# Score tiles of an HGRN2 mixer as two column-half matmuls of 64 keys and 64 queries

## The chip, the core and the metric

The kernel runs on one core of one Trainium2 chip. The metric is the device time of one execution in microseconds (us); the figure for a kernel is the median of its runs.

## The reference

One layer for 128 context tokens and 128 latent tokens, model width 1024, all in float32. Its token mixer has a gated linear recurrence (HGRN2) in both directions with 8 heads of 128 channels; what matters here is its inside-the-sequence part:

```python
b = jnp.cumsum(log_f, axis=3)
diff = b[:, :, :, :, None, :] - b[:, :, :, None, :, :]
decay = jnp.exp(jnp.where(mask, diff, -jnp.inf))
scores = jnp.einsum('bnhtd,bnhtsd,bnhsd->bnhts', q, decay, k)
o_intra = jnp.einsum('bnhts,bnhse->bnhte', scores, v)
```

Each pair of a query t and a key s has a score that contains the product of the forget gates between them, per channel, forward for s before t and backward for s after t; the diagonal has both directions. Around it stand projections of the input (1024 to 8192 columns in all), a depthwise convolution branch, gates, an output projection, and then a mixture of 64 experts (top 8, weights of 3 MB each) with one shared expert.

## The kernel before

**Scores by levels.** The kernel does not scan. A pair (s, t) of different tokens belongs to the level of the highest bit in which s and t differ: masks `((s ^ t) >> level) == 1` for levels 0 to 6 are disjoint and, with the diagonal, cover all 128 x 128 pairs. For level L the keys and queries are held premultiplied with the gates up to the border of their block of 2^L tokens. The tile `k_mix` takes from each block pair the forward keys of the lower half and the backward keys of the upper half (two copies on ScalarE, `mix_keys`, L827), and `query_mix` (L454) reads the fitting queries from two tensors through one strided access pattern. One matmul of 128 keys and 128 queries then makes all scores of a level for one head and sequence, and many others that the mask throws away. There are 16 (head, sequence) pairs, `at_` in the code. Level -1 is the diagonal, from the sum of both keys, `k_sum`.

**Groups and phases.** `scores(level, groups)` (L1771) makes four `at_` per group into one of two PSUM banks (4 and 5, in turn), 4 groups a level. A group waits until the group two before it has been copied out (`sc_used`). VectorE's `score_tiles` (L1157) copies a group into `att`: the diagonal by a multiply with the identity (L1164), a level by `copy_predicated` under its mask (L1166).

**The order around it** is written out by hand (L1813 to L1849). For each level, TensorE does quarters 0, 1 and 2 of a projection (`quarter`, L1751; v0, v1, og0, og1, ga0, ga1, gb0, gb1 for levels -1 to 6), then the scores of groups 0 and 1, quarter 3, and the scores of groups 2 and 3. Each such run of two groups is called a phase here. A projection's weights are split into a high and a low part so that three fast passes give float32 precision: ScalarE makes the high part (L770), VectorE the low part (L1083), and a quarter waits for its low part. VectorE's order in a level is: low parts 0 and 1 of the next projection, copies of groups 0 and 1, low part 2, copies of groups 2 and 3, four multiplies that carry keys and queries to the next level (L1213 to L1216), one for the gate products (L1221), low part 3, and some work of the convolution and of the output gate (L1190, L1234 to L1247). The next level's scores wait for those multiplies and for `mix_keys`.

**After the levels** TensorE does three quarters of the convolution's projection (L1706), the heads' outputs from `att` (L1864 to L1867), transposes and the final states (L1889), which ScalarE copies out (L902). SyncE stores them (L573) and behind that in its queue issues the loads of the experts' weights (L570, later L627) and of the output projection. L1742 to L1746 are the projections after the heads.

**Records.** In the profile one f32 matmul stands as two weight loads (LDWEIGHTS, engine PEld) and two MATMULs, here called records; the 112 matmuls of L1782 are 224 records. The shape 128*128 is rows * columns of the array that are used; an output of 64 partitions uses one half of its columns (128*64), one of 32 a quarter (128*32). L1907 (router shift), L2161 (experts' down projection, two experts side by side) and L1798 (part of u1's bias) are such.

Of the kernel before, what the change touches and what calls it, by code (L numbers as in the profile page):

```python
# [10 lines left out]
U32 = mybir.dt.uint32  # L11
AX = mybir.AxisListType.X

P = 128
# [14 lines left out]
LEVELS = 7  # L29
# [103 lines left out]
def build(nc, A, outs):  # L133
    y_prompt, y_sample, new_state = outs
    ctx = ExitStack()
    with ctx:
# [16 lines left out]
        qk = at("qk", 112, [P, 4, 16 * P])  # L153
# [35 lines left out]
        k_mix = at("k_mix", 197, [P, 16 * P])  # L189
        k_sum = at("k_sum", 197, [P, 16 * P])  # L190
# [260 lines left out]

            eng.wait_ge(proj_ready, fill_no[name, j] + 1)

        def query_mix(level, g):  # L454


            m = 1 << level
            base = qk[:, 0, g * P:(g + 1) * P]
            dims = [list(base.ap[0]), [2 * m, P // (2 * m)], [16 * P + m, 2]]
            if m > 1:  # L460
                dims.append([1, m])
            return bass.AP(base.tensor, base.offset, dims)
# [574 lines left out]
        def _(dve):  # L1037
            own = Own(dve, own_dve)
            V = nc.vector
# [117 lines left out]
            def score_tiles(level, groups=range(4)):  # L1157
                for g in groups:
                    n = 4 * (level + 1) + g
                    dve.wait_ge(sc_ready, n + 1)  # L1160
                    src = bank[4 + n % 2][:, :].rearrange("p (a t) -> p a t", a=4)
                    dst = att[:, 4 * g:4 * g + 4, :]
                    if level < 0:
                        V.tensor_tensor(dst, src, ident.unsqueeze(1).broadcast_to([P, 4, P]), ALU.mult).then_inc(sc_used, 1)  # L1164
                    else:
                        V.copy_predicated(dst, mask_of[level].bitcast(U32), src).then_inc(sc_used, 1)  # L1166

# [461 lines left out]
        def _(pe):  # L1629
# [141 lines left out]
            def scores(level, groups):  # L1771

                for g in groups:
                    n = 4 * (level + 1) + g
                    if n >= 2:
                        pe.wait_ge(sc_used, n - 1)
                    for i in range(4):
                        out, at_ = bank[4 + n % 2][:, i * P:(i + 1) * P], 4 * g + i
                        if level < 0:
                            ins = mm(out, k_sum[:, at_ * P:(at_ + 1) * P], qk[:, 1, at_ * P:(at_ + 1) * P], start=True, stop=True)  # L1780
                        else:
                            ins = mm(out, k_mix[:, at_ * P:(at_ + 1) * P], query_mix(level, at_), start=True, stop=True)  # L1782
                    ins.then_inc(sc_ready, 1)

            def ada_within_u1(q, k):
# [535 lines left out]
```

## Time and profile before

| What | Value |
|---|---|
| median of 3 runs | 847.51 us (847.36 to 848.35) |
| profiled execution | span of 846.6 us; its own time is not given apart |
| TensorE busy | 795.1 us (94%), 5234 records |
| weight loads busy | 543.4 us (64%) |
| VectorE busy | 381.6 us (45%) |
| ScalarE busy | 236.0 us (28%) |
| loads from memory | 284.71 MB, mean 336 GB/s |
| score matmuls (L1780 and L1782) | 32 and 224 records |

The span runs from the first to the last instruction of the profiled execution. Busy time of TensorE overlaps from record to record, since a record is still on its way through the array when the next one starts; so a run of records is timed from start to start, or by the chain, which does not count twice. A row of a view gives start, busy time, engine, line, operation, output<-inputs, shapes and count, and in brackets the idle time ahead with what ended it.

### The profile page before, as it was taken

Reading aid. Unit: us, or ns where it says so; the run is one execution under the profiler, and the core shown is the slowest. Engines: PE = TensorE matmul, PEld = TensorE weight load, DVE = VectorE, ACT = ScalarE, POOL = GpSimd, SP = SyncE. Lnnn points to the kernel's source line nnn. Section 1 sums busy time; section 2 is a strip of 40 time slices with the busy share of each in tenths; the row PEclk is TensorE's granted clock in tenths of the full one; section 3 lists DMA queues with packets and bytes.
Section 4 is the critical chain, followed back from the end, with each engine's and each line's share of the span. In section 5 each row is a group of like instructions: output and inputs, shape, how many; then the busy total and the mean of one; then the engine's idle time right before and its main releaser. Section 6 shows DMA issues by size and latency. Waiting matters only on the chain.

```text
span 846.6 us, 12875 instructions
## 1 busy us (share of the span) xinstructions
PE 795.1 (94%) x5234; PEld 543.4 (64%) x5234; DVE 381.6 (45%) x773; ACT 236.0 (28%) x400; POOL 20.9 (2%) x22
## 2 busy tenths in 40 slices
PE   4999999999999999999999999699999999799974
PEld 1779897999999999855355455254555745355212
DVE  1176999879987664673333222021221211122114
ACT  2163747244354443231112111021111111011002
POOL 1000010000000100200000000000000000000000
PEclk9999999999999999999999999799999999999988
DMA  8999897423524399889999999999999999999995
GB/s 320 387 377 338 285 341 259 169 101 105 195 101 138 112 324 366 325 344 392 366 418 419 414 419 416 418 416 420 413 419 408 416 416 416 416 417 419 415 414 198
DMA packets 81221, 284.71 MB, mean 336 GB/s; under 512 B 5256, under 2 KB 12040, under 8 KB 64520
## 3 DMA queue, kind: packets, MB, share of 16 engines
q1 hardware_dynamic: 80664, 282.55, 85.7%
q10 hardware_dynamic: 496, 1.30, 0.4%
q8 instruction: 43, 0.70, 0.3%
q14 instruction: 18, 0.15, 0.0%
HBM read 280.67 MB, written 3.16 MB: 335 GB/s over the span
## 4 chain that ended last, share of the span: by engine, by line
PE 61%; SPq 20%; DMA 11%; DVE 3%; issue 2%; ACT 2%; POOL 0%; DVEq 0%; POOLq 0%
SPq L627 17%; PE bank L2105 12%; PE bank L2161 6%; PE bank L1720 6%; PE bank L1722 6%; PE bank L1725 6%; DMA chunk<-in_w_expert_down 5%; PE bank L1989 3%; PE bank L1782 3%; PE bank L2012 3%; PE bank L1706 3%; PE bank L1764 3%; DMA chunk<-in_w_expert_gate_up 2%; PE bank L1667 2%; DMA ring<-in_w_out 2%
## 5 line engine op out<-in xcount | busy, mean ns | idle before, releaser
L2105 PE MATMUL bank<-chunk,xg 128*64 128x512 f32 (+2 forms) x1024 | 201.4, 621 | 19.6 <-DMA chunk<-in_w_expert_gate_up 19.3
L2105 PEld LDWEIGHTS bank<-chunk,xg 128*64 128x64 f32 (+2 forms) x1024 | 62.6, 130 | 152.2 <-issue 135.8
L2161 PE MATMUL bank<-chunk,act_t 128*64 128x512 f32 (+2 forms) x480 | 97.4, 613 | 2.1 <-DMA chunk<-in_w_expert_down 2.1
L1519 DVE SCALAR_TENSOR_TENSOR act_r<-bank,w_slot,sil 128x256 f32<-128x256 f32 x26 | 12.6, 484 | 181.4 <-ACT sil L988 181.4
L1531 DVE TENSOR_TENSOR y_lo<-bank,y_hi 128x512 fp32r<-128x512 f32 x52 | 35.9, 691 | 73.7 <-ACT y_hi L1001 73.7
L988 ACT ACTIVATE sil<-bank 128x256 f32<-128x256 f32 x26 | 10.0, 384 | 210.2 <-PE bank L2105 210.2
L1083 DVE TENSOR_TENSOR ring_lo<-ring,ring_hi 128x1024 fp32r<-128x1024 f32 x44 | 52.9, 1220 | 23.6 <-ACT ring_hi L770 23.4
L2161 PEld LDWEIGHTS bank<-chunk,act_t 128*64 128x64 f32 (+2 forms) x480 | 30.0, 129 | 48.7 <-issue 47.9
L1001 ACT ACTIVATE y_hi<-bank 128x512 fp32r<-128x512 f32 x52 | 30.9, 597 | 102.0 <-PE bank L2161 98.0
L1143 DVE SCALAR_TENSOR_TENSOR conv<-upad,dw,conv 128x256 f32<-128x256 f32 x120 | 52.8, 512 | 0.0
L770 ACT ACTIVATE ring_hi<-ring 128x1024 fp32r<-128x1024 f32 x44 | 44.4, 1054 | 27.4 <-PE bank L1746 12.6
L1989 PE MATMUL bank<-sel_p,h_hi 128*128 128x256 f32 x192 | 48.5, 294 | 0.0
L1989 PE MATMUL bank<-sel_p,h_lo 128*128 128x256 f32 x192 | 46.9, 282 | 0.0
L2012 PE MATMUL bank<-y_hi,sel_t 128*128 128x512 f32 x104 | 44.8, 431 | 1.4 <-DVE y_lo L1531 1.4
L1448 DVE COPY xg<-bank 128x512 f32<-128x512 f32 x26 | 17.9, 690 | 54.5 <-PE bank L1989 54.5
L2012 PE MATMUL bank<-y_lo,sel_t 128*128 128x512 f32 x104 | 40.9, 394 | 0.0
L1083 DVE TENSOR_TENSOR w_lo<-ring,w_hi 128x1024 fp32r<-128x1024 f32 x28 | 33.1, 1219 | 10.3 <-ACT w_hi L770 10.3
L1989 PEld LDWEIGHTS bank<-sel_p,h_hi 128*128 128x128 f32 x192 | 36.5, 190 | 0.4
L1989 PEld LDWEIGHTS bank<-sel_p,h_lo 128*128 128x128 f32 x192 | 36.7, 191 | 0.0
L2012 PEld LDWEIGHTS bank<-y_hi,sel_t 128*128 128x128 f32 x104 | 19.5, 187 | 24.0 <-issue 18.2
L1720 PE MATMUL bank<-h_hi,w_hi 128*128 128x256 f32 x224 | 32.4, 287 | 1.4 <-issue 1.4
L1720 PEld LDWEIGHTS bank<-h_hi,w_hi 128*128 128x128 f32 x224 | 28.8, 191 | 7.6 <-issue 4.8
(316 smaller groups left out, 1201.5 us busy)
## 6 DMA issues: line engine op xcount, KB each, us to landing
chunk<-in_w_expert_gate_up SPq DMA_DIRECT2D x128, 1024.0 KB, 20.9
chunk<-in_w_expert_down SPq DMA_DIRECT2D x63, 1024.0 KB, 22.5
ring<-in_w_in SPq DMA_DIRECT2D x16, 2048.0 KB, 10.1
ring<-in_w_ada SPq DMA_DIRECT2D x12, 2048.0 KB, 8.8
ring<-in_w_proj_hgrn SPq DMA_DIRECT2D x2, 2048.0 KB, 8.0
ring<-in_w_out SPq DMA_DIRECT2D x2, 2048.0 KB, 14.0
ring<-in_w_proj_conv SPq DMA_DIRECT2D x1, 2048.0 KB, 7.8
chunk<-in_w_shared_gate_up SPq DMA_DIRECT2D x2, 1024.0 KB, 23.5
```

The lines of the kernel that those rows point to most:

```text
L627: sp.dma_start(dst, src).then_inc(s_chunk[place], 16)
L770: nc.scalar.activation(part_hi(n, q), tile_of(split[n])[:, :, q * P:(q + 1) * P], ACT.Copy).then_inc(w_hi_done, 1)
L1083: V.tensor_tensor(part_lo(n, q), tile_of(split[n])[:, :, q * P:(q + 1) * P], part_hi(n, q).bitcast(F32), ALU.subtract).then_inc(w_lo_done, 1)
L1143: ins = V.scalar_tensor_tensor(dst, src, tap, dst, ALU.mult, ALU.add)
L1531: V.tensor_tensor(y_lo[h][:, :], bank[(3 - b, 2 + b)[h]][:, :], y_hi[h][:, :].bitcast(F32), ALU.subtract).then_inc(y_ready, 1)
L1720: mm(out, part_hi(n, q)[:, k, :], h1_hi[:, k, :], start=(k == 0), stop=False)
L1722: mm(out, part_lo(n, q)[:, k, :], h1_hi[:, k, :], start=False, stop=False)
L1725: ins = mm(out, part_hi(n, q)[:, k, :], h1_lo[:, k, :], start=False, stop=(k == KD - 1))
L1989: ins = mm(bank[part % 2][:, c * 2 * P:(c + 1) * 2 * P], src[:, s, k, :], sel_p[:, s, :], start=(n == 0), stop=(n == 3))
L2012: ins = mm(y_acc[s][h][:, :], sel_t[b][:, s * P:(s + 1) * P], part[h][:, :], start=(first and part is y_hi), stop=(last and part is y_lo))
L2105: ins = mm(bank[2 + b][row:row + width, :], xg[:, k, c:c + width], w[:, k % 4, :], start=(k == 0), stop=(k == KD - 1))
L2161: ins = mm(out[row:row + width, :], act_t[:, c, row:row + width], w[:, c, h * 512:(h + 1) * 512], start=(c == 0), stop=(c == 1))
```

## The change

Each score matmul of 128 keys and 128 queries becomes two of 64 keys and 64 queries. For the diagonal and levels 0 to 5 these are the two blocks on the diagonal of the tile (keys and queries 0 to 63, and 64 to 127), for level 6 the two blocks off it. The block of keys b writes PSUM partitions 64b to 64b + 63. The rest of the bank is not written; therefore the diagonal is no longer multiplied by the identity but copied under it.

```diff
--- before.py
+++ after.py
@@ -451,12 +451,14 @@
 
             eng.wait_ge(proj_ready, fill_no[name, j] + 1)
 
-        def query_mix(level, g):
+        def query_mix(level, g, b):
 
 
             m = 1 << level
-            base = qk[:, 0, g * P:(g + 1) * P]
-            dims = [list(base.ap[0]), [2 * m, P // (2 * m)], [16 * P + m, 2]]
+            if level == LEVELS - 1:
+                return qk[:, 1 - b, g * P + m * (1 - b):g * P + m * (2 - b)]
+            base = qk[:, 0, g * P + 64 * b:g * P + 64 * (b + 1)]
+            dims = [list(base.ap[0]), [2 * m, 64 // (2 * m)], [16 * P + m, 2]]
             if m > 1:
                 dims.append([1, m])
             return bass.AP(base.tensor, base.offset, dims)
@@ -1161,7 +1163,7 @@
                     src = bank[4 + n % 2][:, :].rearrange("p (a t) -> p a t", a=4)
                     dst = att[:, 4 * g:4 * g + 4, :]
                     if level < 0:
-                        V.tensor_tensor(dst, src, ident.unsqueeze(1).broadcast_to([P, 4, P]), ALU.mult).then_inc(sc_used, 1)
+                        V.copy_predicated(dst, ident.unsqueeze(1).broadcast_to([P, 4, P]).bitcast(U32), src).then_inc(sc_used, 1)
                     else:
                         V.copy_predicated(dst, mask_of[level].bitcast(U32), src).then_inc(sc_used, 1)
 
@@ -1775,11 +1777,15 @@
                     if n >= 2:
                         pe.wait_ge(sc_used, n - 1)
                     for i in range(4):
-                        out, at_ = bank[4 + n % 2][:, i * P:(i + 1) * P], 4 * g + i
-                        if level < 0:
-                            ins = mm(out, k_sum[:, at_ * P:(at_ + 1) * P], qk[:, 1, at_ * P:(at_ + 1) * P], start=True, stop=True)
-                        else:
-                            ins = mm(out, k_mix[:, at_ * P:(at_ + 1) * P], query_mix(level, at_), start=True, stop=True)
+                        at_ = 4 * g + i
+                        for b in range(2):
+                            keys = slice(at_ * P + 64 * b, at_ * P + 64 * (b + 1))
+                            col = i * P + 64 * (1 - b if level == LEVELS - 1 else b)
+                            out = bank[4 + n % 2][64 * b:64 * (b + 1), col:col + 64]
+                            if level < 0:
+                                ins = mm(out, k_sum[:, keys], qk[:, 1, keys], start=True, stop=True)
+                            else:
+                                ins = mm(out, k_mix[:, keys], query_mix(level, at_, b), start=True, stop=True)
                     ins.then_inc(sc_ready, 1)
 
             def ada_within_u1(q, k):
```

## Rows read from the trace of the kernel before

**Rows 1.** The page, part 2: the span in 40 slices of 21.2 us.
```profile
PE   4999999999999999999999999699999999799974
...
DVE  1176999879987664673333222021221211122114
...
GB/s 320 387 377 338 285 341 259 169 101 105 195 101 138 112 324 366 325 344 392 366 418 419 414 419 416 418 416 420 413 419 408 416 416 416 416 417 419 415 414 198
```

**Rows 2.** The chain that ended last, 299 to 345 us: start, us, what.
```profile
300.37 1.96 ACT s_new L902 x4
...
302.34 0.38 SPq L573
...
319.77 17.34 DMA ring<-in_w_out
```

**Rows 3.** The chain, 150 to 175, 186 to 197 and 203 to 213 us: score groups.
```profile
154.61 1.79 PE bank L1780 x16
...
171.42 2.67 PE bank L1782 x16
...
188.25 2.16 PE bank L1782 x16
...
193.28 1.93 PE bank L1782 x16
...
205.62 1.79 PE bank L1782 x16
...
210.28 1.79 PE bank L1782 x16
```

**Rows 4.** PE's timeline at 312 us, and line L1907: narrow matmuls between wide ones.
```profile
312.27 0.40 PE L1746 MATMUL bank<-o_lo,ring_hi 128*128 128x256 f32 x2
312.60 1.09 PE L1907 MATMUL bank<-mod,w_r 128*64 128x2 f32 x16
313.63 0.97 PE L1742 MATMUL bank<-o_hi,ring_hi 128*128 128x256 f32 x6
...
314.44 0.88 PE L1744 MATMUL bank<-o_hi,ring_lo 128*128 128x256 f32 x6
...
L1907 PE MATMUL bank<-mod,w_r x16: 197/198/218, 312.6 to 313.5; 128*64 128x2 f32 x16
```

**Rows 5.** Groups by line and shape, 230 to 420 us: a wide f32 matmul of 512 columns.
```profile
L1941 PE MATMUL bank<-shift_row,diag_inv 128*128 128x512 f32 x8 | 3.7, 601 | 0.5 <-ACT diag_inv L968 0.5
```

**Rows 6.** Timeline, 400.3 to 401.7 us: two column halves side by side.
```profile
399.96 2.31 PE L2161 MATMUL bank<-chunk,act_t 128*64 128x512 f32 x10
400.39 0.14 PEld L2161 LDWEIGHTS bank<-chunk,act_t 128*64 128x64 f32 x2 [0.29 <-issue]
```

**Rows 7.** Timeline, 43.3 to 45.2 us: four column quarters side by side.
```profile
43.74 0.16 PEld L1798 LDWEIGHTS bank<-ring,shift_pad 128*32 128x32 f32 x8 [0.33 <-issue]
43.74 1.92 PE L1798 MATMUL bank<-ring,shift_pad 128*32 128x512 f32 x16
```

**Rows 8.** Stretches of levels 2 and 4: PE, PEld, DVE, ACT, POOL busy; clock, DMA.
```profile
206.20:221.30 15.10, 15.10 (x130) 15.10 (x130) 14.63 (x18) 6.83 (x9) 0.00 (x0) 1.00 0.41 140
...
236.60:252.10 15.50, 15.50 (x132) 15.45 (x131) 15.00 (x21) 6.87 (x9) 0.00 (x0) 1.00 0.38 137
```

**Rows 9.** Lines L1164 and L1166: the evacuations; duration min/median/max in ns.
```profile
L1164 DVE TENSOR_TENSOR att<-bank,consts x4: 691/692/692, 155.6 to 161.1; 128x512 f32<-128x512 f32 x4
...
L1166 DVE COPY_PREDICATED att<-consts,bank x28: 726/742/759, 172.8 to 273.1; 128x512 f32<-128x512 uint32 x28
```

**Rows 10.** DVE's timeline, 187 to 213 us.
```profile
187.83 3.65 DVE L1083 TENSOR_TENSOR ring_lo<-ring,ring_hi 128x1024 fp32r<-128x1024 f32 x3
...
208.46 1.37 DVE L1166 COPY_PREDICATED att<-consts,bank 128x512 f32<-128x512 uint32 x2
```

**Rows 11.** DVE's and PE's timelines, 277 to 284 us.
```profile
277.08 1.22 DVE L1216 TENSOR_TENSOR qk<-qk,fg 128x1024 f32<-128x1024 f32 x1
...
283.22 0.61 PE L1864 MATMUL bank<-v_tok,att 128*128 128x128 f32 x4
```

## The prediction

> **What bounds the kernel now.** I read the page's slices first. TensorE is busy in nearly every slice, VectorE is high only up to slice 12, and the bandwidth has two levels: about 100 to 195 GB/s in most slices from 148 to 296 us, and 410 to 420 GB/s from 430 us to the end [rows 1]. So there are two regimes, and the scores (154 to 273 us) lie in the first, where TensorE is the bound. Whether time won there reaches the end is read from the chain: it goes through the projections and scores to the final states copied by ScalarE at 300.4 us; their store at 302.3 us is the gate behind which SyncE queues the expert loads, and a weight load behind those lands 17 us after its issue [rows 2]. From there the loads set the pace. Their starting gate is a result of TensorE's stretch, so an advance at 290 us moves the gate, and all behind it, by the same amount. I found nothing in the load phase that is tied to a fixed time.
>
> **The scores now.** One f32 matmul shows as two records, so a phase (two groups, 8 heads and sequences) has 16. There are two phases in each of 8 levels. On the chain a phase takes 1.79 us, 0.112 us a record; level 0, whose moving operand steps between two tensors at every column, takes 2.67, and level 1's two take 2.16 and 1.93 [rows 3]. Sum: 12 x 1.79 + 2 x 2.67 + 4.09 = 30.9 us, all of it on the path.
>
> **Part 1, the split matmuls.** A phase gets 32 records instead of 16, each with 64 columns of weights and 64 moving. What does one cost? The nearest row is 16 records with 64 weight columns and 2 moving, all in one column half: (1.09 - 0.20) / 15 = 0.059 us each [rows 4]. That is half of 0.112, so alone, one after the other, they win nothing: 32 x 0.059 = 1.89. All depends on whether the two blocks, which write partitions 0 to 63 and 64 to 127, run side by side. The kernel has such work already. A 128x512 f32 record on the whole array costs (3.7 - 0.6) / 7 = 0.44 us [rows 5]. Ten records on two column halves took 2.31 us: (2.31 - 0.59) / 4 = 0.43 for a pair, so the second is free, and their two weight loads of 0.137 us lie within 0.14 us [rows 6]. With four column quarters a round of four also costs (1.92 - 0.6) / 3 = 0.44, and eight loads start within 0.05 us [rows 7]. So both loads and matmuls of different column parts overlap. I take 0.059 us for a pair: 16 pairs, 0.94 us a phase. For level 0 I take half of 2.67, 1.33 a phase; its bounds are 0.94 (the odd steps cost nothing with half the columns) and 2.67 (the two strided streams take turns).
>
> The Trainium skill (TensorE: Matmul & The Clock Gate, Part 3) says that a weight load overlaps a running matmul only where the row groups differ; here they are the same, and by that rule a pair would cost load plus matmul and the phase would win nothing. The trace disagrees already before the change: PEld and PE are both busy for all of 15.10 us [rows 8].
>
> **Part 2, the borders.** Each phase now stands between matmuls of the full array. At 312 us such a border can be read: the last wide record starts at 312.39, so the narrow ones could start at 312.51 and start at 312.60: 0.1 us in. The last narrow one starts at 313.49, the wide ones at 313.63 and their first six take 0.97 instead of 0.88 us: 0.14 + 0.09 = 0.23 us out [rows 4]. Together 0.33 us a phase, 16 x 0.33 = 5.3 us. Bounds: 0 (nothing extra with both operands ready) and 0.6 (twice the row). I take the row itself, which is the same kind of border.
>
> The Trainium skill (TensorEngine Tiling, Key Properties) speaks against this change here: changing the tiling mode drains the engine, and the scores would do that 32 times. The row at 312 us agrees and gives it a size; without a drain the sum would be 5.3 us better.
>
> New sum: 14 x 0.94 + 2 x 1.33 + 5.3 = 21.1 us. TensorE is relieved of 30.9 - 21.1 = 9.8 us.
>
> **Part 3, what is late next.** VectorE. In level 2 it was busy for 14.63 of 15.10 us and in level 4 for 15.00 of 15.50 [rows 8]. TensorE would need 2 x (1.79 - 0.94 - 0.33) = 1.04 us less, 14.1 and 14.5, so it waits for VectorE by about 0.55 us in each. A third place is level 1: TensorE comes to the last quarter of og0 at 188.25 + 2.16 = 190.4 us, and the low part of that quarter is the first of three made from 187.83, ready at 189.0 [rows 3, 10], a slack of 1.4. By then TensorE has gained two phases of level -1 (2 x 0.52), two of level 0 (2 x 1.01) and one of level 1 (0.89), 3.95 us; VectorE's chain hangs on the phase before, and has gained 2.05. 3.95 - 2.05 - 1.4 = 0.5 us of wait. Last, a group is now made in 0.47 us and an evacuation lasts 0.73 to 0.76 [rows 9], so the pair of banks is freed more slowly than filled; across the loop I allow 0.6 us. Together 2.2 us. Bounds: 0.5 (if the borders cost more, TensorE comes later and waits less) and 4 (if they cost nothing). Where the wait goes in level 2: the second phase waits for the evacuation of the first, whose first copy starts at 208.46 and ends 1 us before TensorE wants the bank at 210.28 [rows 3, 10].
>
> **Part 4, the diagonal.** Four evacuations change from a multiply of 0.692 us to a predicated copy of 0.742 [rows 9]: 0.2 us, beside TensorE's next quarter, as VectorE was waiting there. If that cover were gone, it would cost 0.2. The 128 added matmuls come in TensorE's own stream; no DMA, no wait and no other engine's order changes, and level 6 computes the same blocks it keeps now. **After the scores** TensorE has 10 us of convolution projection before the heads, which need VectorE's last query update: it ended at 278.3 against 283.2 [rows 11], so a lead of TensorE over VectorE of up to 4.9 us is absorbed. TensorE's advance therefore arrives whole.
>
> **Sum:** 9.8 - 2.2 = 7.6 us, rounded to 7.5. The profiled span is 846.6 us, 0.9 below the median of 847.51; I expect a span of 839.1 and a median of 840.0.
>
> **Rival 1, pairs don't overlap here (slower).** All side-by-side rows have 512 moving columns; with 64 the four instructions of a pair must be issued every 0.059 us, and the densest steady run in the trace is two instructions in 0.059 us [rows 4]. If that is the ceiling, or loads take turns, a phase costs 1.89 + 0.33 = 2.22 us: 12 x 0.43 + (4.44 - 4.09) + 2 x (2.67 + 0.33 - 2.67) = 6.2 us longer, 853.7. It decides from a pair above 0.091 us, where 16 pairs and the border equal 1.79. For it: no row shows four in 0.059. Against: rows 7, where eight loads start within 0.05 us, so issue alone is fast when they are queued. Nor would it win if a load could not run under a matmul: a pair would cost 0.059 + 0.056 = 0.115, a phase 16 x 0.115 + 0.33 = 2.17, the end 853; rows 8 speak against that, and it has 0.01 of the chance. Chance 0.09 in all. It is also the case in which the change doesn't do what it says.
>
> **Rival 2, partial overlap or dear borders.** A pair at 0.075, level 0's streams taking turns, or a border of 0.5 us: each alone takes 2.5 to 4 us from the gross 9.8, of which less waiting for VectorE gives back about 1. Times 841.7 to 846. Chance 0.20.
>
> **Rival 3, the gain doesn't arrive.** If the load phase were held by something other than the gate at 302.3 us, the time stays at 847.5. Against: rows 2. Chance 0.04.
>
> **Rival 4, cheaper than read.** Borders of 0.15 us and a pair of 0.056: gross 13, but VectorE takes 4 of it back: 838.5. VectorE sets a floor here. It is the low end of my case, not a case apart.
>
> **Numbers.** My case has 0.67 and gives 840.0; with rivals 2 and 4 the range 837.5 to 845.5 holds 0.8, and leaves out rivals 1 and 3 and the worst of rival 2. Faster or slower counts from 0.2% (1.7 us), about what a measurement of this kernel can tell from no change: faster 0.87, same 0.04, slower 0.09.
>
> **What would show it.** Right: 512 score records in place of 256, a phase of about 1.3 us from its start to the next quarter's, two MATMULs of different halves starting within 0.01 us, TensorE idle before og0's last quarter and in levels 2 and 4, released by VectorE, of some 2 us in all; the store of the states at about 295 us. Wrong: a phase at 1.8 us or more (rival 1), no TensorE wait at all with a phase of 1.5 (rival 2), or the store at 295 and the end unmoved (rival 3).

## The result, and the profile after

The changed kernel takes 841.64 us (median of 4 runs, 839.54 to 844.55), the kernel before, run beside it, 847.93 (4 runs, 847.36 to 848.54): ratio 0.9923, interval 0.9899 to 0.9946. A second measurement (the last experiment below) gave 840.12 against 847.84, ratio 0.9917 [0.9891, 0.9944]. It is faster, by 6.3 and 7.7 us, where 7.5 were forecast; the range held both.

| What | Before | After |
|---|---|---|
| profiled execution's time | not given | 841.7 us |
| its span | 846.6 us | 839.6 us |
| TensorE busy, records | 795.1 us, 5234 | 787.4 us, 5490 |
| score records | 32 and 224 | 64 and 448 |
| last column stage of the scores' stretch starts | 272.86 us | 264.60 us |
| heads start | 283.22 us | 275.32 us |
| store of the states | 302.34 us | 294.53 us |

First the page of the kernel after, parts 1 and 2, against [rows 1]:

```profile
PE 787.4 (94%) x5490; PEld 532.3 (63%) x5490; DVE 379.8 (45%) x773; ACT 236.3 (28%) x400; POOL 21.9 (3%) x22
...
DVE  1176999889998664662233221112212111122114
...
GB/s 319 387 383 331 286 337 266 188 101 140 163 111 222 75 345 407 310 315 353 419 418 418 415 418 418 414 419 419 413 418 410 414 418 417 414 418 418 416 413 199
```

The two regimes are the same ones. VectorE's slices 9 to 13 (170 to 275 us) have gone from 79987 to 89998: what TensorE gave up made VectorE denser.

TensorE's timeline after, level 2 (start, us, operation); the counterpart of [rows 3], where a phase of this level took 1.79 us of the chain:

```profile
200.86 1.12 PE L1727 MATMUL bank<-h_lo,ring_hi 128*128 128x256 f32 x8
201.91 1.15 PE L1788 MATMUL bank<-qk,k_mix 128*64 128x64 f32 x32
202.99 1.22 PE L1722 MATMUL bank<-h_hi,ring_hi 128*128 128x256 f32 x8
204.04 1.12 PE L1724 MATMUL bank<-h_hi,ring_lo 128*128 128x256 f32 x8
...
206.19 1.31 PE L1788 MATMUL bank<-qk,k_mix 128*64 128x64 f32 x32
```

In the single records of the first phase (154.51 us) the two halves of a pair start 6 to 7 ns apart, the second pair follows the first after 0.106 us and the others after 0.058 each. That gives the border. Eight wide records go on 0.12 us apart, so the scores could have started at 200.86 + 8 x 0.12 = 201.82; they start 0.09 later. The first pair takes 0.05 more than the others. The last one is through 0.106 + 15 x 0.058 = 0.98 after 201.91, at 202.89, and the wide ones start at 202.99, 0.10 later. Their first eight take 1.05 us to the next start in place of 0.96, 0.09 more. Together 0.33 us, and a phase with its borders is 0.09 + 1.08 + 0.09 = 1.26 us.

Level 0, whose moving operand steps between two tensors at every column, in the same view:

```profile
170.29 1.56 PE L1788 MATMUL bank<-qk,k_mix 128*64 128x64 f32 x32
171.78 1.22 PE L1766 MATMUL bank<-ring_hi,h_hi 128*128 128x256 f32 x8
```

In the single records a pair there follows the one before it after 0.085 us (before the change a record after 0.167).

Start to start (scores to the next projection record) all 16 phases took 29.67 us before and 19.31 after. Of those 19.31, 1.21 us are more than the free length: of the 14 phases outside level 0, which are 1.08 us long where nothing holds them, level 1's two are longer by 0.76 and 0.08, one in each of levels 2 and 3 by 0.17, one in level 5 by 0.03. The second phases of levels 2 and 3 also start late, by 0.13 and 0.22. Together 1.56 us. Of this 0.10 is no wait: in level 1 the pairs follow each other after 0.060 to 0.069 us without a gap. The rest, some 1.45 us, is TensorE waiting for VectorE (the 0.03 in level 5 is too short to have a releaser in the view). The largest and the two in levels 2 and 3, from the waits of the same profile (engine, tile, line <- releaser: us, times, longest) and TensorE's timeline at 187 us:

```profile
PE bank L1722 <- DVE ring_lo L1085: 0.7, 1, 0.7
...
PEld bank L1788 <- DVE att L1168: 0.6, 2, 0.3
```
```profile
185.23 1.19 PE L1788 MATMUL bank<-qk,k_mix 128*64 128x64 f32 x32
187.07 1.22 PE L1722 MATMUL bank<-h_hi,ring_hi 128*128 128x256 f32 x8 [0.66 <-DVE ring_lo L1085]
```

So gross 8.3 + 1.45 = 9.8 us, and 8.3 at the end of the scores.

**From there to the end.** The advance over the kernel before, read on TensorE where the scores of each level start: 0.96 us at level 0, 3.0 at level 1, then 3.6, 4.3, 5.0, 6.0 and 7.1 at level 6; 8.26 at the start of the last column stage (L1708), 7.90 at the first of the heads, 7.81 at the store of the states. Two losses stand behind that. One is the 0.36 us on the way to the heads: before, they started 10.36 us after L1706's first record, now 10.72 after L1708's. SyncE's timeline and the DMA issues of the kernel after (output<-input, KB, us to landing):

```profile
263.62 0.37 SPq L547 DMA_DIRECT2D ring<-in_w_proj_hgrn  x1
264.20 0.87 SPq L560 DMA_DIRECT2D s<-in_state_hgrn  x1
```
```profile
s<-in_state_hgrn SPq DMA_DIRECT2D x1, 0.5 KB, 10.9
```

The heads add a part from the carried state `s`, whose load is issued only when TensorE has passed gb1's last quarter (264.2 us) and lands 10.9 us later, at 275.1. The heads start at 275.32 (before: at 283.22 [rows 11], with the load landing at 282.7). The last score phase lies behind that quarter, so its gain doesn't move the load.

The second loss is at the gather of the tokens for the experts, 357 to 363 us. Windows of the kernel after (busy PE, PEld, DVE, ACT, POOL; granted clock; DMA share; GB/s), and TensorE's timeline there, first after and then before:

```profile
356.00:358.00 2.00, 1.69 (x17) 1.49 (x17) 1.92 (x5) 0.15 (x1) 0.00 (x0) 1.00 1.01 426
358.00:360.00 2.00, 2.00 (x12) 2.00 (x12) 2.00 (x3) 0.00 (x0) 0.00 (x0) 0.54 0.99 414
360.00:362.00 2.00, 2.00 (x13) 2.00 (x12) 1.83 (x6) 0.00 (x0) 0.00 (x0) 0.60 1.05 426
```
```profile
357.60 3.33 PE L2036 MATMUL bank<-sel_p,h_hi 128*128 128x256 f32 x16 [0.31 <-DVE sel_p L1373]
...
365.39 2.18 PE L2030 MATMUL bank<-sel_p,h_hi 128*128 128x256 f32 x16 [0.31 <-DVE sel_p L1371]
```

The granted clock is 0.54 and 0.60 there, near the lower level of 1.2 GHz, and the first sixteen records take 3.33 us; in the kernel before, the same sixteen (L2030) took 2.18 at a clock of 1.00. The advance falls from 7.8 to 6.9 us, and 7.0 are left in the spans (846.6 - 839.6). Whether the change has a part in this is asked below.

### The profile page after: what moved, and what is told of

Same layout as the page of the kernel before. It is cut to its first block, busy times and chain, and to the rows that moved or that the text cites. A ratio compares the mean times of both kernels' runs of the same rounds, so it can differ in the third digit from the quotient of the medians.

```text
span 839.6 us, 13387 instructions
## 1 busy us (share of the span) xinstructions
PE 787.4 (94%) x5490; PEld 532.3 (63%) x5490; DVE 379.8 (45%) x773; ACT 236.3 (28%) x400; POOL 21.9 (3%) x22
## 4 chain that ended last, share of the span: by engine, by line
PE 56%; SPq 20%; DMA 14%; DVE 5%; issue 3%; ACT 2%; POOL 0%; DVEq 0%; POOLq 0%; ACTq 0%
SPq L629 15%; PE bank L2111 11%; PE bank L2167 6%; DMA chunk<-in_w_expert_gate_up 5%; PE bank L1722 5%; DMA chunk<-in_w_expert_down 5%; PE bank L1724 5%; PE bank L1727 5%; PE bank L1995 4%; PE bank L2018 3%; PE bank L1708 3%; PE bank L1766 3%; PE bank L1669 2%; DMA ring<-in_w_out 2%; DMA ring<-in_w_ada 2%
## 5 line engine op out<-in xcount | busy, mean ns | idle before, releaser
L2167 PE MATMUL bank<-chunk,act_t 128*64 128x512 f32 (+2 forms) x480 | 95.7, 597 | 1.7 <-DMA chunk<-in_w_expert_down 1.5
L772 ACT ACTIVATE ring_hi<-ring 128x1024 fp32r<-128x1024 f32 x44 | 44.4, 1054 | 27.6 <-PE bank L1748 12.6
L1085 DVE TENSOR_TENSOR w_lo<-ring,w_hi 128x1024 fp32r<-128x1024 f32 x28 | 33.1, 1218 | 10.3 <-ACT w_hi L772 10.3
## 6 DMA issues: line engine op xcount, KB each, us to landing
ring<-in_w_out SPq DMA_DIRECT2D x2, 2048.0 KB, 14.1
```

What stands on the lines that cost most here:

```text
L772: nc.scalar.activation(part_hi(n, q), tile_of(split[n])[:, :, q * P:(q + 1) * P], ACT.Copy).then_inc(w_hi_done, 1)
L1085: V.tensor_tensor(part_lo(n, q), tile_of(split[n])[:, :, q * P:(q + 1) * P], part_hi(n, q).bitcast(F32), ALU.subtract).then_inc(w_lo_done, 1)
L2167: ins = mm(out[row:row + width, :], act_t[:, c, row:row + width], w[:, c, h * 512:(h + 1) * 512], start=(c == 0), stop=(c == 1))
```

## The experiments

The theory: two column halves run side by side at 0.058 us a pair; what the change saves on TensorE is that, less borders and less waits for VectorE, and it reaches the end through the gate at the store. The rivals: other parts of the edit do it, or it is the smaller matmul and not the side-by-side; the border is something else than the change of width.

**1. The halves not side by side, within a group.** The two loops are exchanged, so that a group's lower half comes first, then its upper half.

```diff
-                    for i in range(4):
-                        at_ = 4 * g + i
-                        for b in range(2):
+                    for b in range(2):
+                        for i in range(4):
+                            at_ = 4 * g + i
```

> The changed kernel with its two loops swapped: in a group all four matmuls of the lower column half come first, then all four of the upper half, so that neighbours share a column half. Same matmuls, same borders. My theory (the gain is the side-by-side run of two column halves): a record costs 0.059 us alone, a phase 32 x 0.059 + 0.25 = 2.1 us in place of 1.2, above the 1.79 of the kernel before; 16 phases are 14 us longer than in the changed kernel, less 1 to 2 us of VectorE waits that vanish: 852.5 to 855 us, slower than the kernel before. Rival (the gain is the smaller amount of work, order is nothing): 841.6.

Measured: 845.29 us (7 runs, 843.35 to 846.73) against 848.42 (16 runs), ratio 0.9955 [0.9935, 0.9975]. TensorE's timeline of this run:

```profile
154.48 1.54 PE L1786 MATMUL bank<-qk,k_sum 128*64 128x64 f32 x32
155.95 1.22 PE L1766 MATMUL bank<-w_hi,h_hi 128*128 128x256 f32 x8
```

The total is 7 us under what was expected. Start to start 1.47 us, between the 1.08 of the changed kernel and the 2 us expected: a miss. In the single records the first of the upper half starts 0.288 us after the first of the lower, when the lower has started 5 of its 8. So the upper half begins while three records of the lower are still to come: the halves overlap over 3 of 8 even in this order. That gave a sharper form of the theory: each column half works through its own records in order, and runs ahead of the program's order by 3 records.

**2. The halves not side by side, over a whole phase.** Both groups' lower halves, then both upper halves; the same matmuls and borders.

```diff
-                for g in groups:
-                    n = 4 * (level + 1) + g
-                    if n >= 2:
-                        pe.wait_ge(sc_used, n - 1)
-                    for i in range(4):
-                        at_ = 4 * g + i
-                        for b in range(2):
+                for b in range(2):
+                    for g in groups:
+                        n = 4 * (level + 1) + g
+                        if n >= 2 and b == 0:
+                            pe.wait_ge(sc_used, n - 1)
+                        for i in range(4):
+                            at_ = 4 * g + i
...
-                    ins.then_inc(sc_ready, 1)
+                        if b:
+                            ins.then_inc(sc_ready, 1)
```

> The changed kernel with the lower column halves of both groups of a phase first and then all the upper ones, so that no two neighbouring score matmuls are of different halves but at one place in the phase. The same 512 score matmuls, the same borders. Theory (each column half has its own queue, which runs only a few records ahead of the program's order: in the run with halves in turn within a group the other half started 5 records of 0.058 us early): 32 records at 0.058 us, less some 5 that overlap at the one change of half, and 0.2 to 0.25 of borders: a phase of 1.75 to 1.95 us against 1.08 to 1.15 in the changed kernel; 14 phases of 0.7 to 0.85 more, 10 to 12 us, total 850 to 853 us, above the kernel before. Rival (the halves run apart whatever the order): phase at 1.1 to 1.5 as with halves in turn within a group, total 842 to 845 us.

Measured: 851.02 us (10 runs, 850.59 to 853.91) against 848.73 (17 runs), ratio 1.0027 [1.0014, 1.0039]: slower than before the change. The timeline:

```profile
154.46 1.90 PE L1786 MATMUL bank<-qk,k_sum 128*64 128x64 f32 x32
156.29 1.22 PE L1766 MATMUL bank<-w_hi,h_hi 128*128 128x256 f32 x8
```

Start to start 1.83 us. The upper half's first record stands 0.753 us after the lower's, when 13 of 16 have started: again 3 ahead. (32 - 3) x 0.058 + 0.15 = 1.83. The signal that the first group is ready also comes later in this run, but TensorE waits for nothing in its scores' stretch (150 to 275 us), so the longer phase is its own. With the order alone exchanged, 9 to 11 us are lost: the gain is the side-by-side and nothing else in the edit, and Rival 1 of the prediction is what happens without it.

**3. The diagonal's copy alone.** The kernel before, with only the predicated copy in place of the multiply.

```diff
-                        V.tensor_tensor(dst, src, ident.unsqueeze(1).broadcast_to([P, 4, P]), ALU.mult).then_inc(sc_used, 1)
+                        V.copy_predicated(dst, ident.unsqueeze(1).broadcast_to([P, 4, P]).bitcast(U32), src).then_inc(sc_used, 1)
```

> The kernel before with the diagonal alone copied under the identity as mask, in place of the multiply. Theory: four instructions 0.05 us longer each, beside TensorE's quarter: within 0.2 us of the kernel before, 847.9. Rival (the copy's longer hold on the banks delays TensorE): 0.2 us or more later at the start of the second phase of the diagonal.

Measured: 849.55 us (10 runs, one of them of 2784 us; the nine others 847.16 to 852.94, their median 848.98) against 848.42, ratio without that one 1.0016 [0.9999, 1.0033]. The copies take 0.738 us in place of 0.692 (line L1164 of this run, ns min/median/max):

```profile
L1164 DVE COPY_PREDICATED att<-consts,bank x4: 729/738/756, 155.6 to 161.1; 128x512 f32<-128x512 uint32 x4
```

TensorE's last column stage starts at 272.84 us against 272.86, and every instruction of TensorE between 60 and 301 us is within 0.03 us of its place before. No cost up to there. The ratio's interval holds 1; what this execution took longer lies behind 301 us, where its clock fell (experiment 10).

**4. The price of a border.** One more matmul between the two groups of each phase, of 2 moving columns, once 128 columns of weights wide (two more borders, narrow to wide and back), once 64 wide (none). Each of the two kernels was run once, so the traces decide here and not the totals.

```diff
+                    if g % 2:
+                        mm(bank[4 + n % 2][:, 0:2], (k_sum if level < 0 else k_mix)[:, 0:P], qk[:, 1, 0:2], start=True, stop=True)
```

In the second run the output is the bank's lower 64 partitions and the weights are `[:, 0:64]`.

> The changed kernel with one extra matmul between the two groups of every phase, 128 weight columns (the full array) and 2 moving columns, written over at once by the group behind it. Theory of the border (leaving and entering the column-half mode costs 0.25 to 0.33 us a pair of borders): the phase grows by 2 x 0.112 for the records and 0.25 to 0.33 for two more borders, 0.47 to 0.55 us; 16 phases 7.5 to 8.8, less what VectorE's waits give back: 847 to 849. Rival (no cost in a change of mode, only the 0.22 of the records): phase plus 0.22, 844 to 845.

> The same with an extra matmul of 64 weight columns in the lower half and 2 moving columns: no change of mode. Theory: the phase grows by 2 x 0.059 = 0.12 us at most, 16 phases 1.9 us less VectorE's part: 842.5 to 843.5. The difference to the wide one is the border's price: 0.35 to 0.44 us a phase, of which 0.11 is the wider weights.

Measured: 845.91 and 842.34 us, the first 1.1 us under its range, the second 0.2. TensorE's timeline at like places, first of the wide one, then of the narrow one:

```profile
203.98 0.69 PE L1790 MATMUL bank<-qk,k_mix 128*64 128x64 f32 x16
204.59 0.39 PE L1780 MATMUL bank<-qk,k_mix 128*128 128x2 f32 x2
204.91 0.69 PE L1790 MATMUL bank<-qk,k_mix 128*64 128x64 f32 x16
205.52 1.22 PE L1722 MATMUL bank<-h_hi,ring_hi 128*128 128x256 f32 x8
```
```profile
202.32 0.69 PE L1790 MATMUL bank<-qk,k_mix 128*64 128x64 f32 x16
...
202.84 0.27 PE L1790 MATMUL bank<-qk,k_mix 128*64 128x64 f32 x1
202.86 0.20 PE L1780 MATMUL bank<-qk,k_mix 128*64 128x2 f32 x1
202.92 0.66 PE L1790 MATMUL bank<-qk,k_mix 128*64 128x64 f32 x15
203.51 1.22 PE L1722 MATMUL bank<-h_hi,ring_hi 128*128 128x256 f32 x8
```

Phases of 1.54 and 1.19 us against 1.08. The narrow one adds 0.11, its two records of 0.055. The wide one adds 0.46, of which its two records of twice the width are 0.22 (16 records of 128 weight columns and one moving column take 1.81 us start to start, L1847 of the changed kernel, 0.113 each): 0.24 us are left for a pair of borders with nothing else between. In the phase itself it was 0.33, of which 0.09 are the wide stream's slower first eight; 0.09 + 0.05 + 0.10 = 0.24 is what the two turns themselves took there too. The border is real and lies in the change of width, not in the added instruction. By the rule of the Trainium skill (TensorEngine Tiling (Array Packing), Key Properties) that a change of the tiling mode drains the engine the trace agrees; the size is this run's. The wide run also shows what comes next: its last column stage starts 5.0 us after that of the narrow one, yet its heads 4.8, both waiting for the state's load (0.9 and 1.1 us).

**5. Four column quarters.** 32 keys a block, four blocks, with 32 queries each for the diagonal and levels 0 to 4; in level 5 a block meets its neighbour (b ^ 1), in level 6 the 64 queries of the other half. The queries' access pattern (`query_mix`) is cut to match, which isn't shown.

```diff
...
-                        for b in range(2):
-                            keys = slice(at_ * P + 64 * b, at_ * P + 64 * (b + 1))
-                            col = i * P + 64 * (1 - b if level == LEVELS - 1 else b)
-                            out = bank[4 + n % 2][64 * b:64 * (b + 1), col:col + 64]
+                        for b in range(4):
+                            keys = slice(at_ * P + 32 * b, at_ * P + 32 * (b + 1))
+                            col, width = i * P + 32 * b, 32
+                            if level == LEVELS - 2:
+                                col = i * P + 32 * (b ^ 1)
+                            if level == LEVELS - 1:
+                                col, width = i * P + 64 * (1 - b // 2), 64
+                            out = bank[4 + n % 2][32 * b:32 * (b + 1), col:col + width]
```

> The changed kernel with blocks of 32 keys: 4 matmuls per head and sequence, each in a column quarter, with 32 queries (64 in level 6). A round of four quarter records takes the place of two rounds of pairs. If loads and streams of the array are the bound (theory A), a round costs about 0.03 us, a phase 16 x 0.03 = 0.5 plus borders 0.25, 0.75 in place of 1.2; TensorE wins 7 us, but VectorE, which has no reserve in most levels, takes back all but 1 to 3: 838.5 to 840.5. If the issue of instructions is the bound at about 0.015 us each (theory B; a pair is 4 instructions in 0.059 us, so this isn't excluded), a round of 8 instructions costs 0.118, a phase 16 x 0.118 = 1.9 plus 0.25: 851 to 854.

Measured: 838.05 us (4 runs, 837.82 to 842.13) against 848.11 (10 runs), ratio 0.9894 [0.9854, 0.9933]; 0.45 us under the range of theory A, and theory B is refuted. The timeline:

```profile
154.64 0.76 PE L1791 MATMUL bank<-qk,k_sum 128*32 128x32 f32 x64
155.34 1.22 PE L1767 MATMUL bank<-w_hi,h_hi 128*128 128x256 f32 x8
```

64 records in 0.70 us, a round of four in 0.031: issuing is no limit down to (0.76 - 0.20) / 63 = 9 ns a record. TensorE now waits 3.4 us for VectorE in the levels. From the waits of this run:

```profile
PE bank L1723 <- DVE ring_lo L1086: 1.8, 1, 1.8
PE bank L1793 <- DVE att L1169: 1.6, 5, 0.7
```

**6. The wait before og0's last quarter.** The changed kernel with that quarter's low part made between the key and the query multiplies of level 0, instead of after them.

```diff
+                if level == 0:
+                    split_lo(n_split, (3,))
...
-                if n_split < split.index("ph0"):
+                if level and n_split < split.index("ph0"):
```

> The changed kernel with VectorE's low part 3 of og0 made after the two key multiplies of level 0, ahead of the query multiplies and the gate products. Theory (TensorE's wait of 0.66 us before og0's last quarter comes from that part's place in VectorE's order): the wait vanishes, TensorE's next phases come up to 0.66 us earlier, but VectorE's own load in levels 1 and 2 is unchanged and takes back a part: 0.2 to 0.7 us faster than the changed kernel. Rival (VectorE is the bound from there on, the wait just moves to level 2): no change.

Measured: 840.63 us (7 runs, 838.8 to 844.85) against 848.11, ratio 0.9913 [0.9886, 0.994]: no difference from the changed kernel that can be told. The wait of 0.66 us is gone, but the next phase starts at 189.89 against 190.14, only 0.25 earlier, because 0.52 us of wait now stand before it, where VectorE has yet to free the bank:

```profile
189.89 1.35 PE L1790 MATMUL bank<-qk,k_mix 128*64 128x64 f32 x32 [0.52 <-DVE att L1168]
```

So the rival was right in kind: most of the wait moved, though to the next phase of level 1 and not to level 2. Then the windows of this run show

```profile
194.00:196.00 2.00, 2.00 (x11) 2.00 (x10) 2.00 (x2) 0.92 (x1) 0.00 (x0) 0.50 1.02 378
196.00:198.00 2.00, 2.00 (x13) 2.00 (x13) 1.97 (x3) 1.09 (x2) 0.00 (x0) 0.67 0.43 167
```

a granted clock of 0.50 and 0.67, where it was 1.00 in the changed kernel: 2 x 0.50 + 2 x 0.33 = 1.7 us lost, against some 0.9 of waits won. The last column stage starts at 265.29, 0.7 us later than in the changed kernel.

**7. The state's load first.** It is issued ahead of the load for the next column stage, behind the same gate.

```diff
+                if name == "ph1":
+                    filled(sp, "gb1", 1)
+                    sp.dma_start(s0[:, :, :], A["state_hgrn"][0, 0].rearrange("a h k v -> k (a h) v")).then_inc(s_s0, 16)
...
-            filled(sp, "gb1", 1)
-            sp.dma_start(s0[:, :, :], A["state_hgrn"][0, 0].rearrange("a h k v -> k (a h) v")).then_inc(s_s0, 16)
```

> The changed kernel with the load of the carried state issued on the sync queue ahead of the load for the next phase, instead of behind it. Theory (the heads wait for the state load: in the changed kernel it is issued at 264.2 us, lands 10.9 us later at 275.1 and the heads start at 275.32, so that 0.44 of the 8.26 us by which the last column stage starts earlier is lost): the state lands some 3 us earlier after its gate, the heads follow the last column stage at the old distance less the wait, and the advance at the heads is 8.2 to 8.3 us in place of 7.8; total 0.4 us under the changed kernel, which is at the edge of what the comparison can tell, so the trace decides. Rival (the heads wait for VectorE's last operand and the load only happens to land beside it): the advance at the heads stays at 7.8, total unchanged. If the other load, now behind, is late for its use, its first reader starts later and the total rises by that much.

Measured: 840.31 us (4 runs, 839.24 to 842.06) against 848.73, ratio 0.9899 [0.988, 0.9918]. The totals can't tell it from the changed kernel; the trace can. From the DMA issues and TensorE's timeline of this run:

```profile
s<-in_state_hgrn SPq DMA_DIRECT2D x1, 0.5 KB, 6.7
```
```profile
273.65 1.46 PE L1709 MATMUL bank<-conv,ring 128*128 128x256 f32 x6
274.95 0.61 PE L1871 MATMUL bank<-v_tok,att 128*128 128x128 f32 x4
```

Issued at 263.56, it lands at 270.3. The heads start 10.47 us after the last column stage's first record instead of 10.72 (0.11 more than before the change, the border's slower first records), and the advance at the heads is 8.27 us, where it was 7.90, and at the store 8.28, where it was 7.81. Of the 0.47 us at the store 0.12 was there at the column stage already; 0.35 is the load. Theory and number hold.

**8 and 9. All together, and one step more.** The quarters with the early low part and the state's load first; then the same with the convolution's gain and bias (four VectorE instructions) on ScalarE (their removal from VectorE isn't shown):

```diff
+                        act.wait_ge(c_scaled, CC)
+                        for c in range(CC):
+                            nc.scalar.activation(conv[:, c, :], conv[:, c, :], ACT.Identity, scale=vec[:, R_CNG + c:R_CNG + c + 1], bias=vec[:, R_CNB + c:R_CNB + c + 1]).then_inc(cn_done, 1)
```

> The kernel with 32-key blocks in four column quarters (838.05 us), with the low part of og0's third quarter moved between the key and the query multiplies of level 0 (which took away the 1.8 us wait of TensorE on VectorE there), and with the state load issued first. Theory (both waits are real and stand on the chain): TensorE's 1.8 us wait before og0's last quarter goes to under 0.3, of which some comes back as waits for the copies in levels 2 and 4 (1.6 us of such waits now, up to 2.5 then); the heads' wait for the state goes: 0.5 to 1.5 us under the quarters alone, 836.5 to 837.6 us. Rival (VectorE's total in the levels is the bound, not one step's place): the wait moves whole to the copies, total 838 as with the quarters alone.

> The kernel of e9_quarters_combined with the gain and bias of the convolution (four VectorE instructions) on ScalarE. Theory (VectorE's load in the levels is what is left over the score phases): VectorE sheds its four instructions in the levels' stretch and TensorE's waits for the copies in level 4 shrink by that, total 0.2 to 0.6 us below e9_quarters_combined. Rival (ScalarE's own work for the levels is then late): waits appear on ScalarE's tiles and the total is level with or above it.

Measured: 837.84 us (6 runs, 837.0 to 841.39), ratio 0.9877 [0.9858, 0.9896], and 838.31 (5 runs, 836.34 to 839.52), ratio 0.9868 [0.985, 0.9885]. These are the best two of the study and can't be told from each other, nor surely from the quarters alone. TensorE's timeline of the first of them, at level 1:

```profile
183.18 0.77 PE L1796 MATMUL bank<-qk,k_mix 128*32 128x32 f32 x64 [0.18 <-DVE qk L1222]
...
188.44 0.46 PE L1796 MATMUL bank<-qk,k_mix 128*32 128x32 f32 x32 [1.42 <-DVE att L1170]
```

The 1.8 us wait for the low part is gone and 1.42 us of it stand before the next phase, where VectorE has yet to free the bank: the waits for the banks are 3.2 us, that for `qk` 0.2, so 3.4 in all, as with the quarters alone. The rival of that run was right, in the total (838 against the 836.5 to 837.6 of the theory) and in the trace: the wait follows VectorE's total work there, not the place of one step. The last column stage starts at 262.53 against 262.84; what the order of the loads gave (0.29 us at the heads) did arrive. With four instructions less on VectorE the waits for `att` fell from 3.2 to 2.1 us. But this execution's clock was 0.75, 0.50, 0.50 and 0.55 in the four windows from 190 to 198 us and cost 3.4 us there, 1.7 more than in the other, and after such a drop TensorE also waits less (in experiment 6 the waits in levels 2 and 3 were gone behind it), so the fall can't be put down to the four instructions alone; no total came of it, where 0.2 to 0.6 us had been expected.

**10. The changed kernel once more.**

> The changed kernel itself, once more. In its profiled execution the advance was 7.8 us up to 361 us, and then 0.9 us went at the gather of the tokens (L2036), which ran at a granted clock of 0.54 and 0.60 for 4 us, where the same work before ran at 1.00. Theory (the clock's drops fall differently in each execution, and the change has no part in it): with the scores' stretch as it was (last column stage at 264.6, heads at 275.3, store of the states at 294.5), the drops elsewhere this time, the advance after the gather within 1 us of that at the store, either way; median 840 to 842.5. Rival (the new schedule brings the drop to the gather each time): again a clock under 0.7 there and the same 0.9 us lost.

Measured: 840.12 us (6 runs, 838.93 to 846.1) against 847.84 (11 runs), ratio 0.9917 [0.9891, 0.9944]. Its profiled execution took 839.25, with a span of 837.4. The gather this time (timeline and windows):

```profile
355.96 2.17 PE L2036 MATMUL bank<-sel_p,h_hi 128*128 128x256 f32 x16 [0.31 <-DVE sel_p L1373]
```
```profile
356.00:358.00 2.00, 2.00 (x17) 2.00 (x18) 2.00 (x3) 0.00 (x0) 0.00 (x0) 1.00 0.98 410
```

Clock 1.00 and 2.17 us. And the kernel of experiment 3, whose schedule is that of before, has the drop there that the kernel before did not show:

```profile
364.00:366.00 2.00, 1.69 (x12) 1.55 (x12) 1.97 (x5) 0.00 (x0) 0.00 (x0) 0.63 1.02 430
366.00:368.00 2.00, 2.00 (x11) 2.00 (x11) 2.00 (x4) 0.00 (x0) 0.00 (x0) 0.51 0.99 408
```

So the 0.9 us is the execution's and not the change's. The advance at the store was 7.73 us in this run, and at 328 us it jumped to 9.43. There the loads of the output projection ended sooner: from the store of the states to the first use of the last of them (ScalarE, L772) 34.8 us passed in the kernel before and in the changed one (294.53 to 329.35), 33.1 in this run (294.61 to 327.71). Over the thirteen traces of this case the same stretch is between 33.1 and 34.8, whatever the kernel. Together with the clock's drops it may account for much of the spread of 2 to 5 us between runs; no trace of a long run was kept, so that isn't shown.

## Why the prediction was right, and where it was off

- **Part 1, the pairs.** Right. 0.058 us a pair against 0.059 taken, 0.085 in level 0 against half of 0.167, no waiting of loads. By the Trainium skill's rule (TensorE: Matmul & The Clock Gate, Part 3) that a weight load overlaps only where the row groups differ, a phase would have won nothing. The trace does not agree: the row groups are equal, a load takes 0.138 us (L1786, L1788), and a pair with its two loads passes every 0.058 us. Even in experiment 2, where neighbours share a column half, a record starts every 0.058 us.
- **Part 2, the borders.** Right: 0.33 us a phase in the timeline. Experiment 4 splits it: 0.24 for the change of width both ways, 0.09 in the wide records behind.
- **Part 3, what is late next.** Right in kind and in two of its places, smaller in size: 1.45 us of 2.2. The wait before og0's last quarter was 0.66 (0.5 forecast). That in level 2 came (0.13 and 0.17 of 0.55), level 3 had a like one (0.22 and 0.17) instead of level 4, which had none. The allowance of 0.6 for the pace of the copies was not needed. The step that failed is the setting of TensorE's need against VectorE's busy time level by level (14.1 us against 14.63, 14.5 against 15.00): busy time is no floor, and what TensorE waits for is when VectorE gets to a copy, not how long it is busy in a level. The same 21 instructions of level 4 were busy for 15.00 us before and for 14.76 after: 14.41 in the window below, which ends at 246.00, and 0.35 behind it. The window and VectorE's timeline of levels 2 and 4 after, then a row of its timeline in level 4 before:

```profile
231.50:246.00 14.50, 14.50 (x171) 14.05 (x168) 14.41 (x21) 6.90 (x9) 0.00 (x0) 1.00 0.42 146
203.12 2.36 DVE L1085 TENSOR_TENSOR ring_lo<-ring,ring_hi 128x1024 fp32r<-128x1024 f32 x2 [0.89 <-ACT ring_hi L772]
...
231.52 2.36 DVE L1085 TENSOR_TENSOR ring_lo<-ring,ring_hi 128x1024 fp32r<-128x1024 f32 x2 [1.24 <-ACT ring_hi L772]
...
244.97 1.38 DVE L1243 TENSOR_SCALAR conv<-conv,vec 128x256 f32<-128x256 f32 x4
...
241.58 1.63 DVE L1166 COPY_PREDICATED att<-consts,bank 128x512 f32<-128x512 uint32 x2 [0.21 <-PE bank L1782]
```

  Before, VectorE waited twice for a group of the second phase (0.21 us, and 0.14 inside the row); after, it waited for none. A multiply shows as 1.22 us and the next starts 1.13 after it, a copy as 0.72 to 0.76 and the next starts 0.63 after it; at a wait that overlap is lost. VectorE begins a level with two low parts, and its first copy ends 3.02 us after that start (203.12 to 206.14); TensorE wants the bank 4.15 us after its own start (1.08 + 3.07). So VectorE may start 1.13 us behind TensorE. It started 1.21 behind in level 2, 1.30 in level 3, 0.70 in level 4 and 0.96 in level 5, and only levels 2 and 3 had the wait. In level 2 it was not busy until then but had waited 0.89 us for ScalarE's high part; this is worked out from the rows, and no run tried it.
- **The sum on TensorE.** 9.8 us gross forecast, 9.8 found; 7.6 net forecast, 8.3 found at the end of the scores.
- **"TensorE's advance therefore arrives whole."** This step failed. I named VectorE's last query update as the only thing the heads need and gave it 4.9 us of slack. They also need the carried state, and its load had 0.5 us of slack and a gate (gb1's last quarter) ahead of the last phase's gain. Of 8.26 us 7.8 arrived; experiment 7 gives back 0.35. The rest is the border of that phase.
- **Behind the store.** The gate moved all that follows, as the chain said: 7.81 at the store, and 7.7 to 7.8 on the loads issued from 317 to 348 us (some issues before those had 7.1 to 7.2). I had costed nothing for the clock; in the first profiled execution it took 0.9 there, in the second nothing.
- **The total.** 840.0 was forecast. The store's advance gives 847.9 - 7.8 = 840.1; the second median, 840.12, is that, the first, 841.64, is 1.5 above it. Errors cancelled in part: waits 0.75 smaller, the state's load and the border behind it 0.45 dearer. That the second median meets the forecast to 0.1 us is luck: runs of the changed kernel spread from 838.9 to 846.1.
- **The rivals.** Rival 1 (no overlap) was put at 853.7; with the overlap taken away by order the kernel took 851.0, less than that because the halves still overlap by 3 records, and level 0's phases took 2.52 us start to start, as before, with no more for the border. Rival 2's terms were not met. Rival 3 is refuted by 7.8 us arriving at the store and behind it. Rival 4's floor by VectorE is what experiments 5 and 9 ran into: at their free lengths the phases of experiment 5 are 14 x 0.39 + 2 x 0.67 = 6.8 us shorter, level 6 with its 64 queries gives 0.7 of that back, more waits for VectorE take 1.9 and the clock 1.7, and the heads moved by 1.7; the 0.8 left over I haven't placed.

## What to carry to other kernels

Where a matmul uses only part of its output, cut it into blocks that go to different column parts of the array, and put neighbours in program order on different parts: the order is worth as much as the cut. Count the borders with full-width work (0.33 us a pair here), so keep narrow matmuls together in long runs. Before calling an advance whole, list every operand of the first consumer, the DMAs with their gates too, and ask which gate lies ahead of the gain.

## What the runs showed that I had not expected

- **Each column half has its own order.** With all lower records first, the upper half started after 13 of 16 (after 5 of 8 in the shorter runs), 3 records ahead of the program's order; and in experiment 4's narrow run a score record of the upper half starts at 202.84, before the second record of the 2-column matmul ahead of it in the program (202.86). The Trainium skill (TensorE: Matmul & The Clock Gate, Part 3) has matmuls start strictly in program order; across column parts these starts don't.
- **The clock and the scores' stretch.** Between 190 and 198 us the granted clock fell to the lower level, 1.2 GHz (windows of 2 us with 0.50 to 0.75), in all four traces of the kernels with quarters or with the early low part, and in none of the nine others. In the windows of the quarters' run:

```profile
192.00:194.00 2.00, 2.00 (x14) 2.00 (x13) 2.00 (x3) 0.08 (x1) 0.00 (x0) 0.61 0.91 285
194.00:196.00 2.00, 2.00 (x11) 2.00 (x11) 2.00 (x2) 1.93 (x2) 0.00 (x0) 0.53 1.02 391
```

  It costs 2 x 0.39 + 2 x 0.47 = 1.7 us. What brings it about wasn't settled: TensorE had been busy without a wait since 185.8 us there, but in the changed kernel it was so from 187.07 to 206 at a clock of 1.00. At the gather (354 to 368 us) it came in three of thirteen traces, with and without the change.
- **The place of a load in its queue.** The carried state took 6.7 us to land when issued first (6.7 and 6.8 in the two other kernels with that order), and 10.7 to 12.1 behind the 2 MB of weights in the ten others. The share of the queue's order alone is shown by experiment 7.
